# The recurrent layer as one block: x blocks first, gate blocks beside the first ten units, output in another order

## The chip, the cores and the metric

One NeuronCore of a Trainium2 chip runs the kernel. Each engine (TensorE or PE, VectorE or DVE, ScalarE or ACT, GpSimd or POOL, SyncE or SP) works through its own list of instructions in order, and they meet only at semaphores. The metric is the time of one execution on the device in microseconds; the median of three runs before the change is 4291.94 us (4291.45 to 4293.98).

## What is computed

A two-layer trunk over 512 latent tokens and 256 context tokens of width 1024. Layer 0 is a gated and attending mixer, then a mixer of experts that gathers two rows of a table for each of 128 choices of each token. Layer 1 is a recurrent block followed by the same kind of expert mixer on the latent tokens. Only the recurrent block is touched:

```
z = h @ w_in; zc = hc @ w_in                      # 1024 -> 2 x 1280
gate, xr = z[..., :D_RNN], z[..., D_RNN:]
xr = centred_dwconv(xr, conv_w, conv_b)            # and the context's
for d in range(2):                                 # forward, backward
    r = sigmoid(xb @ wa[d] + ba[d]); i = sigmoid(xb @ wx[d] + bx[d])
    a = exp(-8 r softplus(-lam)); u = sqrt(1 - a*a) * i * xr
    h_seq = scan(a, u)                             # the latent scan starts from the context's end
y = (gelu(gate) * (h_seq[0] + h_seq[1])) @ w_out
x = x + g1 * y
```

The 1280 channels are ten blocks of 128 (RB = 10), and wa and wx act inside one block.

## The kernel before, in words

`trunk` runs its stages one after another: modulation, mixer of layer 0, experts, `mixer_rg_stage` (L1132), experts. A stage is a block of instruction lists, one for each engine, and the next begins when all engines have left it. Channels lie on the 128 partitions, tokens (256 + 512) along the free dimension.

The recurrent layer is two such blocks. `rg_input_part` (L1147) normalises and transposes the tokens into `hT`, then projects the ten x blocks (L1259): weights in a ring of six (`W`, L1185), results in four PSUM banks (`MM`), copied by ScalarE into `raw` (L1204), and convolved by VectorE into `XC` (L1239, L1241). After a block's last matmul TensorE waits for its own semaphore and raises `block_done`, which lets SyncE refill the slot. The gate matrices `wg` are loaded behind the tenth x block.

`rg_scan_part` (L1269) has twenty units: a unit is one block in one direction. The order is blocks 0 to 4 forward, 0 to 4 backward, 5 to 9 forward, 5 to 9 backward, so there are four groups of five. For a unit TensorE makes two products of 772 columns (L1341) into a ring of three PSUM pairs (`ps`), ScalarE takes Sigmoids of them (L1380, L1385; each raises `ri_taken`) and a Tanh (L1390), GpSimd multiplies by `XC` (L1409). After five units ScalarE does five Exps (L1397) and five Sqrts (L1399), GpSimd a second product (L1413), and VectorE the rest: a product (L1425), the context scan (L1433 or L1436), the latent scan (L1434 or L1437) and, backward, the sum (L1443) and the product with the gate (L1445, `y_done`). From the second group on the first Sigmoid of a unit waits for the scan of the unit five earlier (`scanned`), because they share the tiles `A`, `Mm` and `IX`.

The ten gate blocks (L1328, weights in a ring of three, L1314) are projected in pairs: two before unit 0, two after each group of five units. ScalarE takes each pair from PSUM with a Gelu (L1369) at the start of a group and after the last. At the end the output projection (L1358) does, after all ten `y_done`, the left 512 columns for the four token tiles and then the right; VectorE scales and adds each result (L1456, L1458). The left half of `w_out` goes over `hT` once the gates are done (L1317), the right half over `big` once all units are scanned (L1319).

The job order that matters on TensorE before the change:

```
for b in range(2):
    project_gate(b)
for u, (b, d) in enumerate(units):
    ...                        # two products, ring of three
    if u % NBG == NBG - 1:
        for b in range(2 * (u // NBG) + 2, 2 * (u // NBG) + 4):
            project_gate(b)
pe.wait_ge(y_done, RB)
```

Of the kernel before, what the change touches and what calls it, by code (L numbers as in the profile page):

```python
# [24 lines left out]
P = 128  # L25
TILE = 64
D = 1024
# [1104 lines left out]
def mixer_rg_stage(nc, io, mod_dram, X, ident, eps):  # L1132

    with ExitStack() as outer:
        mo = Pool(nc, outer, "rg")
        XC = mo.sb("XC", [P, RB, XCW])
        G = mo.sb("G", [P, RB, SEQ])
        wg = mo.sb("wg", [P, 4, RB, P])
        g1 = mo.sb("g1", [P, D])
        hT = mo.sb("hT", [P, DC, TOK])  # L1140
        cl, cl2 = mo.sb("cl", [P, 2, RB]), mo.sb("cl2", [P, 2, RB])
        ba, bx = mo.sb("ba", [P, 2, RB]), mo.sb("bx", [P, 2, RB])
        rg_input_part(nc, io, mod_dram, X, ident, eps, hT, XC, G, wg, g1, cl, cl2, ba, bx)
        rg_scan_part(nc, io, X, hT, XC, G, wg, g1, cl, cl2, ba, bx)


def rg_input_part(nc, io, mod_dram, X, ident, eps, hT, XC, G, wg, g1, cl, cl2, ba, bx):  # L1147

    RING = 6
    with ExitStack() as ctx:  # L1150
        m = Pool(nc, ctx, "rgi")
        normbc = m.sb("normbc", [P, 5 * D])
        hN = m.sb("hN", [P, 2, D])
        W = m.sb("W", [P, RING, DC, P])
        raw = m.sb("raw", [P, 2, RAWW])
# [3 lines left out]
        TR = m.ps("TR", [P, 2, D])  # L1159
        MM = m.ps("MM", [P, 4, 512])  # L1160
# [3 lines left out]
        small_in, late_in = m.sem("small_in"), m.sem("late_in")  # L1164
        mm_ready, mm_free, conv_done, dve_step, e_ready = (
            m.sem(x) for x in ("mm_ready", "mm_free", "conv_done", "dve_step", "e_ready")
        )
        block_done, zeros, abs_ready = m.sem("block_done"), m.sem("zeros"), m.sem("abs_ready")

        with nc.Block() as block:  # L1170

            @block.sync
            def _(sp):
# [6 lines left out]
                w = io["rg_w_in"][0].rearrange("(c p) n -> p c n", p=P)  # L1180
                for b in range(RB):
                    c0 = DR + b * P
                    if b >= RING:
                        sp.wait_ge(block_done, b - RING + 1)
                    sp.dma_start(W[:, b % RING, :, :], w[:, :, c0 : c0 + P]).then_inc(w_in[b % RING], 16)  # L1185
                sp.dma_start(wg[:], io["rg_gatesT"]).then_inc(late_in, 16)
                sp.dma_start(g1[:], mod_dram[1, 1, 2].partition_broadcast(P)).then_inc(late_in, 16)
                sp.wait_ge(late_in, 32)

            @block.scalar  # L1190
            def _(act):
# [6 lines left out]
                for b in range(RB):  # L1198
                    if b >= 2:
                        act.wait_ge(conv_done, b - 1)  # L1200
                    for part, (r0, n) in enumerate(((RAW_CTX, CTX), (RAW_LAT, SEQ))):
                        job = 2 * b + part
                        act.wait_ge(mm_ready, job + 1)
                        nc.scalar.copy(raw[:, b % 2, r0 : r0 + n], MM[:, job % 4, 0:n]).then_inc(mm_free, 1)  # L1204

            @block.vector
            def _(dve):
                st = Steps(dve, dve_step)
                nc.vector.memset(raw[:], 0.0).then_inc(zeros, 1)
                norm.vector(nc, dve, st)  # L1210
                dve.wait_ge(small_in, 16 * 5)


# [17 lines left out]

# [3 lines left out]
                for b in range(RB):  # L1235
                    y, x = XC[:, b, :], raw[:, b % 2, :]
                    dve.wait_ge(mm_free, 2 * b + 2)
# [9 lines left out]

            @block.tensor
            def _(pe):
# [319 lines left out]
```

## Time and profile before

| | us |
|---|---|
| median of three runs | 4291.94 |
| the profiled execution | 4295.2 |
| its span | 4293.4 |
| recurrent layer in it | 2531.36 to 2943.15 |
| normalising and transposing | to 2561.65 |
| ten x blocks on TensorE | 2561.65 to 2672.30 |
| first gate pair | 2681.76 to 2697.7 |
| twenty units, to VectorE's last product | 2697.7 to 2870.16 |
| output projection | 2870.22 to 2942.35 |

The span is the time from the first instruction to the last of one profiled execution; all positions are microseconds from its start. A line of the trace in order of time gives the start, how long the group of instructions lasted, the engine, the line of the kernel, output and input tiles, the count, and in square brackets how long the engine had been idle before it and what released it. A matmul of 32-bit floats stands as two instructions. The granted clock is that of TensorE, as a share of 2.4 GHz.

### The profile page before, as it was taken

To read this page: it belongs to the slowest core of one execution; us is meant where nothing else is said; L and a number is where in the kernel's file an instruction comes from. 1 tells how busy PE (TensorE), PEld (TensorE's weight loads), DVE (VectorE), ACT (ScalarE), POOL (GpSimd) and SP (SyncE) were. 2 spreads that over 40 slices of the span, in tenths; PEclk is the share of its full clock that TensorE was granted. 3 is DMA by queue.
4 is the path that set the end of the run, shared out by engine and by line. 5 is a ranking of instruction groups with operands and counts; after the bars stand their busy time and mean duration, and the time that the engine had idled before them with its cause. 6 is when DMAs were issued, how large, how long until landed. Compare 5 with 4: busy or idle time off the path is not lost. (4 is left out here: it accounts for less than half of the span.)

```text
span 4293.4 us, 44802 instructions
## 1 busy us (share of the span) xinstructions
PE 2815.9 (66%) x15696; PEld 1165.6 (27%) x15696; DVE 2599.5 (61%) x5783; ACT 1202.1 (28%) x3845; POOL 1596.1 (37%) x1324
## 2 busy tenths in 40 slices
PE   3698956766666666656655558866766566665554
PEld 0355533322222222222211125433332222221111
DVE  1227268876676676676664453553887666766544
ACT  0112133332222222222222220631333222222222
POOL 0000034445444444444444410431444444444443
PEclk8799978888877778888887779988898888788777
DMA  9510099999999999999999961115999999999998
GB/s 400 227 40 1 1 376 416 408 416 419 419 415 416 411 413 419 419 412 418 416 411 420 420 248 61 32 54 220 419 412 412 417 418 417 413 419 418 411 420 349
DMA packets 226706, 1465.34 MB, mean 341 GB/s; under 512 B 23632, under 2 KB 46416, under 8 KB 59184
## 3 DMA queue, kind: packets, MB, share of 16 engines
q0 software_dynamic: 184320, 1342.26, 75.8%
q1 hardware_dynamic: 42160, 120.22, 7.3%
q8 instruction: 124, 2.03, 0.2%
q14 instruction: 102, 0.84, 0.0%
HBM read 1460.19 MB, written 2.20 MB: 341 GB/s over the span
## 5 line engine op out<-in xcount | busy, mean ns | idle before, releaser
L1121 PE MATMUL peer_psY<-peer_UV,peer_diag 64*64 64x512 f32 x10240 | 1687.2, 788 | 1192.3 <-ACT peer_diag L851 1190.6
L794 POOL DMA_INDIRECT peer_UV<-in_peer_uv,peer_experts x1280 | 1510.3, 1180 | 2410.7 <-PE peer_psY L1121 1592.5
L1026 DVE CUSTOM_DVE_ANT_0 peer_UV<-peer_UV,peer_h 128x1024 f32<-128x1024 f32 x1280 | 1564.5, 1224 | 1004.7 <-DMA peer_UV<-in_peer_uv,peer_experts 1001.2
L1121 PEld LDWEIGHTS peer_psY<-peer_UV,peer_diag 64*64 64x64 f32 x10240 | 398.0, 160 | 2324.9 <-ACT peer_diag L851 1885.6
L833 ACT ACTIVATE peer_act_out<-peer_dots 128x2 f32<-128x2 f32 x640 | 130.4, 204 | 2094.8 <-DVE peer_dots L1026 2094.0
L851 ACT ACTIVATE peer_diag<-all_fold,peer_wgt 128x64 f32<-128x64 f32 x1280 | 375.4, 340 | 20.9
L1079 PEld LDWEIGHTS peer_psq<-peer_hT,peer_wq 128*128 128x128 f32 x2560 | 326.7, 211 | 113.0 <-issue 92.0
L1079 PE MATMUL peer_psq<-peer_hT,peer_wq 128*128 128x128 f32 x2560 | 341.9, 297 | 18.2 <-DMA peer_wq<-in_peer_wq 15.7
L841 ACT ACTIVATE peer_wgt<-peer_act_out,peer_gate 128x1 f32<-128x1 f32 x1280 | 307.0, 286 | 21.6 <-ACT peer_act_out L833 0.2
L1409 POOL TENSOR_TENSOR rgs_big<-rgs_big,rg_XC 128x772 f32<-128x772 f32 x20 | 41.9, 2097 | 227.7 <-ACT rgs_big L1385 227.7
L1259 PE MATMUL rgi_MM<-rg_hT,rgi_W 128*128 128x256 f32 (+1 forms) x320 | 108.0, 497 | 3.8 <-PE rgi_MM L1259 2.5
L200 PE MATMUL mod_acc<-mod_W,mod_sT 128*2 128x512 f32 x384 | 55.8, 745 | 82.5 <-DMA mod_W<-in_mod_wT 82.5
L1026 DVE DVE_READ_ACCUMULATOR2_ANT peer_dots<- 128x1 f32 x1280 | 105.2, 82 | 0.0
L187 DVE TENSOR_TENSOR mod_bias<-mod_acc,mod_bias 2x512 f32<-2x512 f32 x24 | 16.5, 687 | 118.1 <-PE mod_acc L200 117.5
L1341 PE MATMUL rgs_ps<-rg_XC,rg_wg 128*128 128x386 f32 x160 | 63.5, 551 | 28.1 <-ACT rgs_A L1380 28.1
L1425 DVE SCALAR_TENSOR_TENSOR rgs_big<-rgs_A,rgs_big 128x772 f32<-128x772 f32 x20 | 31.4, 1569 | 81.4 <-POOL rgs_big L1413 81.4
L1328 PE MATMUL rgs_psG<-rg_hT,rgs_WG 128*128 128x512 f32 x160 | 73.2, 618 | 9.5 <-DMA rgs_WG<-in_rg_w_in 9.5
L1259 PEld LDWEIGHTS rgi_MM<-rg_hT,rgi_W 128*128 128x128 f32 x320 | 61.7, 195 | 49.7 <-issue 43.3
L822 ACT COPY peer_qT<-peer_psq 128x256 f32<-128x256 f32 x80 | 29.7, 371 | 152.7 <-PE peer_psq L1079 152.7
L555 PE MATMUL ab_MM<-ab_hT,ab_WB 128*128 128x384 f32 x192 | 63.7, 486 | 0.0
L804 ACT ACTIVATE peer_UV<-all_X 128x1024 f32<-128x1024 f32 x10 | 10.4, 1042 | 185.1 <-PEq L110 185.1
L1091 PEld LDWEIGHTS peer_psS<-peer_keys,peer_qT 128*128 128x128 f32 x320 | 42.0, 191 | 66.4 <-issue 66.4
(189 smaller groups left out, 2319.0 us busy)
## 6 DMA issues: line engine op xcount, KB each, us to landing
mod_W<-in_mod_wT SPq DMA_DIRECT2D x24, 2048.0 KB, 23.2
peer_UV<-in_peer_uv,peer_experts POOLq DMA_INDIRECT x1280, 11.1
peer_wq<-in_peer_wq SPq DMA_DIRECT2D x2, 7168.0 KB, 26.9
rgi_W<-in_rg_w_in SPq DMA_DIRECT2D x10, 512.0 KB, 7.1
rgs_WG<-in_rg_w_in SPq DMA_DIRECT2D x10, 512.0 KB, 3.8
ab_WA<-in_ab_w_in SPq DMA_DIRECT2D x1, 4096.0 KB, 17.9
ab_WB<-in_ab_w_in SPq DMA_DIRECT2D x1, 4096.0 KB, 27.3
ab_WA<-in_ab_w_out SPq DMA_DIRECT2D x1, 4096.0 KB
```

Source lines behind the costliest of these rows:

```text
L200: ins = nc.tensor.matmul(acc[held(c), t % 2, :], sT[:, :, k], W[:, t % 2, c, k, :], start=(k == 0), stop=(k == DC - 1),)
L555: ins = nc.tensor.matmul(out, W[:, c, c0 : c0 + P], hT[:, c, h * HT : (h + 1) * HT], start=(c == 0), stop=(c == DC - 1))
L794: pool.indirect_dma_start(UV[:, g % RING, :], None, uv_tab, bass.IndirectOffsetOnAxis(ap=experts[:, j % 2, s : s + 1], axis=0)).then_inc(u ...
L833: st.then(nc.scalar.activation(act_out[:, a : a + 2], dots[:, a : a + 2], ACT.Gelu_apprx_tanh))
L841: nc.scalar.activation(wgt[:, a + i : a + i + 1], act_out[:, a + i : a + i + 1], ACT.Copy, scale=gate[:, j % 2, hd, k : k + 1],)
L851: nc.scalar.activation(diag[:, g % DIAGS, :], fold[:], ACT.Copy, scale=wgt[:, a + i : a + i + 1]).then_inc(diag_ready, 1)
L1026: nc.vector.tensor_tensor_reduce(UV[:, r, 0:D], UV[:, r, 0:D], h[:, j % 2, :], 1.0, 0.0, ALU.mult, ALU.add, dots[:, g % DOTS : g % DOTS + ...
L1079: ins = nc.tensor.matmul(psq[:, c % 2, s, :], wq[:, k, c0 : c0 + P], hT[:, j % 2, k, :], start=(k == 0), stop=(k == DC - 1),)
L1121: ins = nc.tensor.matmul(psY[held, j % 2, i, :], diag[rows, g % DIAGS, :], UV[rows, g % RING, D + PART * c : D + PART * c + PART], start=( ...
L1259: ins = nc.tensor.matmul(MM[:, job % 4, 0 : a1 - a0], W[:, b % RING, k, :], hT[:, k, a0:a1], start=(k == 0), stop=(k == DC - 1),)
L1328: ins = nc.tensor.matmul(psG[:, b % 2, :], WG[:, b % WG_RING, k, :], hT[:, k, CTX:TOK], start=(k == 0), stop=(k == DC - 1))
L1341: ins = nc.tensor.matmul(ps[:, job % 3, h, 0:HALF], wg[:, 2 * k + d, b, :], XC[:, b, h * HALF : (h + 1) * HALF], start=True, stop=True,)
```

## The change

The two blocks become one. Gone are the end of the first block, the second ring of weights and the separate loads. In the one block:

- TensorE projects the ten x blocks and goes straight on to unit 0; behind each of units 0 to 9 it projects one gate block (`follows`). All twenty projections share one ring of four weight slots (`W`) and two PSUM banks (`psG`, in place of `MM` with four). `block_done` follows each gate block as well.
- The gate matrices `wg` are loaded behind the fourth x block.
- ScalarE copies each gate block from PSUM into `G`, after the Tanh of the unit that it stands behind (`take`), and applies the Gelu later, in place, five at a time: before groups 2 and 3 (`gelus`).
- Both halves of `w_out` and `g1` are requested when the twentieth block is projected; they go over `hT` and over the ring and `raw` (`late`).
- The output goes by token tile, both halves of its columns in turn. The first four outputs take their first five channel blocks before any of the last five (`output(n, 0, NBG)`), and each channel block waits for its own `y_done`.
- The host lays `rg_w_in` and `rg_w_out` out so that each load reads one contiguous run for each partition. Tiles of the normalisation share memory with tiles of the scans.

```
+        big = m.sb("big", [P, 2 * NBG * XCW])
+        Mm, IX = (
+            big[:, s * NBG * XCW : (s + 1) * NBG * XCW].rearrange("p (i t) -> p i t", i=NBG) for s in range(2)
+        )
+        normbc = big[:, 0 : 5 * D]
+        hN = big[:, 5 * D : 7 * D].rearrange("p (b d) -> p b d", b=2)
+        late = m.sb("late", [P, RING * D + 2 * RAWW])
+        W = late[:, 0 : RING * D].rearrange("p (r k n) -> p r k n", r=RING, k=DC)
+        raw = late[:, RING * D :].rearrange("p (b t) -> p b t", b=2)
+        flat = hT[:].rearrange("p c t -> p (c t)")
+        W_half = [x[:, 0 : RB * 512].rearrange("p (k n) -> p k n", k=RB) for x in (flat, late)]
+        g1 = flat[:, RB * 512 : RB * 512 + D]
...
+        ps, psG = m.ps("ps", [P, 3, 2, 512]), m.ps("psG", [P, 2, 512])
+        TR = ps[:, 0:2, :, :].rearrange("p a b c -> p a (b c)")
...
+        first = [("x", b) for b in range(RB)]
+        follows = {u: ("g", u) for u in range(RB)}
+        blocks = first + [follows[u] for u in range(RB)]
+        turn_of = {kb: n for n, kb in enumerate(blocks)}
+        jobs = [
+            (kind, b, part) for kind, b in blocks for part in ((0, 1) if kind == "x" else (1,))
+        ]
+        job_of = {j: n for n, j in enumerate(jobs)}
...
-                w = io["rg_w_in"][0].rearrange("(c p) n -> p c n", p=P)
-                for b in range(RB):
-                    c0 = DR + b * P
-                    if b >= RING:
-                        sp.wait_ge(block_done, b - RING + 1)
-                    sp.dma_start(W[:, b % RING, :, :], w[:, :, c0 : c0 + P]).then_inc(w_in[b % RING], 16)
-                sp.dma_start(wg[:], io["rg_gatesT"]).then_inc(late_in, 16)
-                sp.dma_start(g1[:], mod_dram[1, 1, 2].partition_broadcast(P)).then_inc(late_in, 16)
-                sp.wait_ge(late_in, 32)
+                for n, (kind, b) in enumerate(blocks):
+                    if n >= RING:
+                        sp.wait_ge(block_done, n - RING + 1)
+                    src = io["rg_w_inT"][b + (RB if kind == "x" else 0)].rearrange("p (k n) -> p k n", k=DC)
+                    sp.dma_start(W[:, n % RING, :, :], src).then_inc(w_in[n % RING], 16)
+                    if n == RING - 1:
+                        sp.dma_start(wg[:], io["rg_gatesT"]).then_inc(wg_in, 16)
+                sp.wait_ge(block_done, len(blocks))
+                sp.dma_start(W_half[0], io["rg_w_outT"][0].rearrange("p (k n) -> p k n", k=RB)).then_inc(wout_in, 16)
+                sp.dma_start(g1, mod_dram[1, 1, 2].partition_broadcast(P)).then_inc(wout_in, 16)
+                sp.wait_ge(conv_done, RB)
+                sp.dma_start(W_half[1], io["rg_w_outT"][1].rearrange("p (k n) -> p k n", k=RB)).then_inc(wout_in, 16)
+            @block.tensor
+            def _(pe):
+                def project(kind, b):
+                    n = turn_of[kind, b]
+                    pe.wait_ge(w_in[n % RING], 16 * (n // RING + 1))
+                    for part in (0, 1) if kind == "x" else (1,):
+                        a0, a1 = span[part]
+                        job = job_of[kind, b, part]
+                        if job >= 2:
+                            pe.wait_ge(mm_free, job - 1)
+                        for k in range(DC):
+                            ins = nc.tensor.matmul(
+                                psG[:, job % 2, 0 : a1 - a0], W[:, n % RING, k, :], hT[:, k, a0:a1],
+                                start=(k == 0), stop=(k == DC - 1),
+                            )
+                        ins.then_inc(mm_ready, 1)
+                    pe.wait_ge(mm_ready, job + 1)
+                    pe.sem_inc(block_done, 1)
+                norm.tensor(nc, pe)
+                pe.wait_ge(norm.hT_ready, 2 * NT)
+                for kind, b in first:
+                    project(kind, b)
+                pe.wait_ge(wg_in, 16)
+                for u, (b, d) in enumerate(units):
+                    pe.wait_ge(conv_done, b + 1)
+                    for k in range(2):
+                        job = 2 * u + k
+                        if job >= 3:
+                            pe.wait_ge(ri_taken, job - 2)
+                        for h in range(2):
+                            ins = nc.tensor.matmul(
+                                ps[:, job % 3, h, 0:HALF], wg[:, 2 * k + d, b, :], XC[:, b, h * HALF : (h + 1) * HALF],
+                                start=True, stop=True,
+                            )
+                        ins.then_inc(ri_ready, 1)
+                    if u in follows:
+                        project(*follows[u])
+                pe.wait_ge(ri_taken, 2 * len(units))
+                pe.wait_ge(mm_free, len(jobs))
+                pe.wait_ge(wout_in, 16 * 3)
+                def output(n, k0, k1):
+                    t, h = n // 2, n % 2
+                    for k in range(k0, k1):
+                        if n < 4:
+                            pe.wait_ge(y_done, k + 1)
+                        ins = nc.tensor.matmul(
+                            out_banks[n % 4], G[:, k, t * P : (t + 1) * P], W_half[h][:, k, :],
+                            start=(k == 0), stop=(k == RB - 1),
+                        )
+                    return ins
+                for n in range(4):
+                    output(n, 0, NBG)
+                for n in range(2 * LT):
+                    if n >= 4:
+                        pe.wait_ge(x_done, n - 3)
+                    output(n, NBG if n < 4 else 0, RB).then_inc(out_ready, 1)
...
+                def take(kind, b):
+                    for part in (0, 1) if kind == "x" else (1,):
+                        job = job_of[kind, b, part]
+                        act.wait_ge(mm_ready, job + 1)
+                        if kind == "x":
+                            if b >= 2:
+                                act.wait_ge(conv_done, b - 1)
+                            r0, n = ((RAW_CTX, CTX), (RAW_LAT, SEQ))[part]
+                            nc.scalar.copy(raw[:, b % 2, r0 : r0 + n], psG[:, job % 2, 0:n]).then_inc(mm_free, 1)
+                        else:
+                            nc.scalar.copy(G[:, b, :], psG[:, job % 2, :]).then_inc(mm_free, 1)
+                def gelus(g):
+                    for b in range(g * NBG, (g + 1) * NBG):
+                        act.wait_ge(mm_free, job_of["g", b, 1] + 1)
+                        nc.scalar.activation(G[:, b, :], G[:, b, :], ACT.Gelu_apprx_tanh).then_inc(gelu_done, 1)
...
+                for kind, b in first:
+                    take(kind, b)
+                act.wait_ge(small_in, 16 * 5)
+                for g0 in range(0, len(units), NBG):
+                    if g0 >= 2 * NBG:
+                        gelus(g0 // NBG - 2)
+                    for i in range(NBG):
+                        u = g0 + i
+                        b, d = units[u]
+                        act.wait_ge(ri_ready, 2 * u + 1)
+                        if u >= NBG:
+                            act.wait_ge(scanned, u - NBG + 1)
+                        nc.scalar.activation(
...
+                        nc.scalar.activation(Mm[:, i, :], A[:, i, :], ACT.Tanh, scale=cl[:, d, b : b + 1]).then_inc(
+                            th_ready, 1
+                        )
+                        if u in follows:
+                            take(*follows[u])
...
+                dve.wait_ge(wout_in, 16 * 3)
                 for n in range(2 * LT):
-                    h, t = n // LT, n % LT
+                    t, h = n // 2, n % 2
...
+    w = inp["rg_w_in"][0].reshape(DC, P, 2 * RB, P)
+    io["rg_w_inT"] = f(w.transpose(2, 1, 0, 3).reshape(2 * RB, P, D))
+    w = inp["rg_w_out"][0].reshape(RB, P, 2, 512)
+    io["rg_w_outT"] = f(w.transpose(2, 1, 0, 3).reshape(2, P, RB * 512))
```

## Rows read from the trace of the kernel before

**Rows 1.** The page: its row of DMA load, and the chain that ended last.

```profile
DMA  9510099999999999999999961115999999999998
...
DMA 17%; PE 6%; DVE 5%; ACT 2%; issue 1%; POOL 0%; DVEq 0%; SPq 0%; ACTq 0%; POOLq 0%
```

**Rows 2.** In order of time, TensorE: x blocks, first gate pair, units, next pair.

```profile
2650.88 10.56 PE L1259 MATMUL rgi_MM<-rg_hT,rgi_W 128*128 128x256 f32 x32 [0.31 <-PE rgi_MM L1259]
2661.74 10.56 PE L1259 MATMUL rgi_MM<-rg_hT,rgi_W 128*128 128x256 f32 x32 [0.31 <-PE rgi_MM L1259]
2681.76 16.11 PE L1328 MATMUL rgs_psG<-rg_hT,rgs_WG 128*128 128x512 f32 x32 [9.46 <-DMA rgs_WG<-in_rg_w_in]
2697.70 13.15 PE L1341 MATMUL rgs_ps<-rg_XC,rg_wg 128*128 128x386 f32 x40
2710.69 13.89 PE L1328 MATMUL rgs_psG<-rg_hT,rgs_WG 128*128 128x512 f32 x32
```

**Rows 3.** In order of time, SyncE's queue: gate weights and both output halves.

```profile
2677.76 118.62 SPq L1314 DMA_DIRECT2D rgs_WG<-in_rg_w_in  x10
2845.18 0.37 SPq L1317 DMA_DIRECT2D rg_hT<-in_rg_w_out  x1
2868.74 0.37 SPq L1319 DMA_DIRECT2D rgs_big<-in_rg_w_out  x1
```

**Rows 4.** In order of time, ScalarE: last x copy, group 0, start of group 1.

```profile
2672.34 0.58 ACT L1204 COPY rgi_raw<-rgi_MM 128x512 f32<-128x512 f32 x1 [6.44 <-PE rgi_MM L1259]
...
2691.04 0.60 ACT L1369 ACTIVATE rg_G<-rgs_psG 128x512 f32<-128x512 f32 x1 [11.99 <-PE rgs_psG L1328]
2697.91 0.60 ACT L1369 ACTIVATE rg_G<-rgs_psG 128x512 f32<-128x512 f32 x1 [6.27 <-PE rgs_psG L1328]
...
2712.64 1.28 ACT L1397 ACT_TABLE_LOAD   x1
...
2729.92 1.28 ACT L1380 ACT_TABLE_LOAD   x1 [4.23 <-DVE rgs_HF L1434]
2731.22 0.90 ACT L1380 ACTIVATE rgs_A<-rgs_ps,rg_ba 128x772 f32<-128x772 f32 x1
```

**Rows 5.** In order of time, TensorE: start of the output projection.

```profile
2870.22 27.76 PE L1358 MATMUL rgs_ps<-rg_hT,rg_G 128*128 128x512 f32 x60 [25.07 <-DVE rg_G L1445]
```

**Rows 6.** In order of time, VectorE: products of blocks 5 and 9, last output.

```profile
2851.99 0.69 DVE L1445 TENSOR_TENSOR rg_G<-rg_G,rgs_back 128x512 f32<-128x512 f32 x1
...
2869.47 0.69 DVE L1445 TENSOR_TENSOR rg_G<-rg_G,rgs_back 128x512 f32<-128x512 f32 x1
...
2940.94 0.69 DVE L1456 TENSOR_TENSOR rgs_scan_ctx<-rgs_psG,rg_g 128x512 f32<-128x512 f32 x1 [7.17 <-PE rgs_psG L1358]
```

**Rows 7.** In order of time, TensorE: what group 1's first Sigmoid lets go.

```profile
2732.17 2.86 PE L1341 MATMUL rgs_ps<-rg_XC,rg_wg 128*128 128x386 f32 x8 [3.69 <-ACT rgs_A L1380]
```

**Rows 8.** Stretches: start:end, length, busy by engine, granted clock, DMA share, GB/s.

```profile
2575.00:2672.00 97.00, 94.52 (x288) 53.75 (x287) 33.76 (x36) 8.32 (x18) 0.00 (x0) 1.00 0.15 54
2682.00:2688.00 6.00, 6.00 (x10) 2.53 (x11) 0.00 (x0) 0.00 (x0) 0.00 (x0) 0.66 0.49 116
2870.00:2874.00 4.00, 3.78 (x5) 1.70 (x6) 0.17 (x1) 0.00 (x0) 0.00 (x0) 0.53 0.89 336
```

**Rows 9.** In order of time, ScalarE: group 1's end, Gelus, last Sigmoid.

```profile
2750.30 1.28 ACT L1397 ACT_TABLE_LOAD   x1
...
2760.97 1.28 ACT L1369 ACT_TABLE_LOAD   x1
2762.26 1.08 ACT L1369 ACTIVATE rg_G<-rgs_psG 128x512 f32<-128x512 f32 x2
2767.55 1.28 ACT L1380 ACT_TABLE_LOAD   x1 [4.20 <-DVE rgs_back L1437]
...
2830.90 0.90 ACT L1385 ACTIVATE rgs_big<-rgs_ps,rg_bx 128x772 f32<-128x772 f32 x1
```

More of the change, by code:

```diff
@@ new lines, in _ @@
+                act.wait_ge(small_in, 16 * 5)
[9 more added lines that the diff above has]
+                        nc.scalar.activation(
+                            A[:, i, :].rearrange("p (a k) -> p a k", a=2), ps[:, 2 * u % 3, :, 0:HALF], ACT.Sigmoid,
+                            bias=ba[:, d, b : b + 1],
+                        ).then_inc(ri_taken, 1)
+                        act.wait_ge(ri_ready, 2 * u + 2)
+                        nc.scalar.activation(
+                            IX[:, i, :].rearrange("p (a k) -> p a k", a=2), ps[:, (2 * u + 1) % 3, :, 0:HALF], ACT.Sigmoid,
+                            bias=bx[:, d, b : b + 1],
+                        ).then_inc(ri_taken, 1)
+                        act.wait_ge(ri_taken, 2 * u + 1)
+                        nc.scalar.activation(Mm[:, i, :], A[:, i, :], ACT.Tanh, scale=cl[:, d, b : b + 1]).then_inc(
+                            th_ready, 1
+                        )
+                        if u in follows:
+                            take(*follows[u])
+                    for i in range(NBG):
+                        b, d = units[g0 + i]
+                        act.wait_ge(th_ready, g0 + i + 1)
+                        nc.scalar.activation(A[:, i, :], A[:, i, :], ACT.Exp, scale=cl2[:, d, b : b + 1]).then_inc(a_ready, 1)
+                    for i in range(NBG):
+                        nc.scalar.activation(Mm[:, i, :], Mm[:, i, :], ACT.Sqrt, scale=-1.0).then_inc(sqrt_ready, 1)
@@ new lines, in _ @@
+            @block.gpsimd
+            def _(pool):
+                for g0 in range(0, len(units), NBG):
+                    for i in range(NBG):
+                        b, d = units[g0 + i]
+                        pool.wait_ge(ri_taken, 2 * (g0 + i) + 2)
+                        nc.gpsimd.tensor_tensor(IX[:, i, :], IX[:, i, :], XC[:, b, :], ALU.mult).then_inc(gx_ready, 1)
+                    for i in range(NBG):
+                        pool.wait_ge(gx_ready, g0 + i + 1)
+                        pool.wait_ge(sqrt_ready, g0 + i + 1)
+                        nc.gpsimd.tensor_tensor(IX[:, i, :], IX[:, i, :], Mm[:, i, :], ALU.mult).then_inc(in_ready, 1)
@@ L1246, in _ @@
                     ins.then_inc(conv_done, 1)
-            @block.tensor
-            def _(pe):
-                norm.tensor(nc, pe)
-                pe.wait_ge(norm.hT_ready, 2 * NT)
-                for b in range(RB):
-                    pe.wait_ge(w_in[b % RING], 16 * (b // RING + 1))
-                    for part, (a0, a1) in enumerate(((0, CTX), (CTX, TOK))):
-                        job = 2 * b + part
-                        if job >= 4:
-                            pe.wait_ge(mm_free, job - 3)
-                        for k in range(DC):
-                            ins = nc.tensor.matmul(
-                                MM[:, job % 4, 0 : a1 - a0], W[:, b % RING, k, :], hT[:, k, a0:a1],
-                                start=(k == 0), stop=(k == DC - 1),
-                            )
-                        ins.then_inc(mm_ready, 1)
-                    pe.wait_ge(mm_ready, job + 1)
-                    pe.sem_inc(block_done, 1)
@@ L1445, in scan @@
                         nc.vector.tensor_tensor(G[:, b, :], G[:, b, :], out, ALU.mult).then_inc(y_done, 1)
+                for b in range(RB):
+                    convolve(b)
                 for u in range(len(units)):
```

192 lines of the change are left out of this document (29 added, 163 removed).

## Prediction

> **What bounds the kernel now.** I read the page first: its chain of work that ended last and its row of DMA load [rows 1]. Nearly all that is listed belongs to the expert stages, which gather from memory with the DMA engines over nine tenths busy; the change touches neither of them. In the row of DMA load there is a trough of five slices, of some 107 us each, in the second half: part of it is the recurrent layer, the stretch from 2531 to 2943 us. There the trace in order of time decides, engine by engine, and I look for one thing: which wait ends last at each hand-over.
>
> The stretch has five parts. Normalising runs to 2561.6. Ten x blocks, each projected in 10.87 us, make TensorE the bound until 2672.30 (2661.74 + 10.56) [rows 2]. Then comes a hole: the block ends, SyncE issues the first gate load at 2677.76 [rows 3], TensorE stands idle for 9.46 us and projects two gate blocks from 2681.76 to 2697.7, and only then come the first units [rows 2]. In the scan part a ring of ScalarE, GpSimd and VectorE sets the pace: after each group of five units the Sigmoids of the next wait for a scan, as the 4.23 us before the table load at 2729.92 show [rows 4]. The other eight gate blocks lie on TensorE while ScalarE is in Exp and Sqrt, and nobody waits for them. Last comes the output projection: TensorE is the bound from 2870.22, just after VectorE's last product [rows 5, 6], until 2940.94 [rows 6]. The second half of the weights was issued at 2868.74 [rows 3] and is needed only after 34 us of work on the first half, so no weight load is waited for there.
>
> **The hole.** It goes. After the last x block TensorE needs only the 0.31 us that it spends between blocks (10.87 less 10.56) [rows 2], so unit 0 starts at 2672.61. Gone from the front are 9.46 us of idleness and two gate blocks, 16 us. The gate weights come in the same ring as the x weights; a slot is refilled three blocks ahead, about 29 us, and a load of this size was waited for by TensorE for four microseconds (2677.76 to 2681.76) [rows 2, 3], so I cost the loads at nothing. Ring 4 for 6 and gate tables behind the fourth load: nothing for the same reason; without that cover each late load would cost its 4 us.
>
> **Two PSUM banks for four in the projections.** Job j waits for the copy of job j-2. The copy takes 0.58 us [rows 4] and lies beside a job of at least 3.7 us (10.56 less the 6.87 of the larger job). Cost nothing; without cover 0.6 us a job.
>
> **The gate blocks beside the first ten units.** Now each of units 0 to 9 is followed on TensorE by one gate block. A unit takes 2.60 us (2697.70 to 2710.69 is five) [rows 2]; a gate block 6.87 us (the Gelus start at 2691.04 and 2697.91) [rows 4], 16 instructions of 0.429; and 0.31 us between blocks. The period is 9.78 us. ScalarE's three activations for a unit end well inside it, so TensorE becomes the bound. ScalarE copies gate block 4 before the Exps of group 0, because it is in order: at 2672.61 + 5 x 9.78 - 0.31 the block is done, plus 0.04 and a copy of 0.59, so the Exp load starts at 2721.8. It started at 2712.64 [rows 4]: 9.2 us later, though the hole is gone.
>
> From there to the release of the next Sigmoids nothing changes (Exp, Sqrt, product on GpSimd, first scan): 17.28 us, 2712.64 to 2729.92 [rows 4], so 2739.1, the Sigmoid 1.30 later [rows 4], and TensorE 0.95 after that Sigmoid's start (2731.22 to 2732.17) [rows 4, 7]: 2741.4. TensorE meanwhile has done unit 5, gate block 5 and the first half of unit 6 at 2672.61 + 6 x 9.78 + 1.30 = 2732.6. The second half needs a PSUM pair that unit 5's Sigmoid gives back, and behind this wait are queued gate blocks 6 to 9. So TensorE idles 8.8 us in the middle of its now longest run of work. Then come 1.30 + 6.87 + 0.31, three periods of 9.78, less the last 0.31: 37.5 us.
>
> **The clock after the idle stretch.** After 9.5 us idle the two gate blocks took 16.11 us for 13.89 later on [rows 2], 2.2 more; the granted clock was 0.66 in 2682 to 2688, between the levels of 1.2 and 2.4 GHz, and 1.00 in the busy 97 us before [rows 8]. After the 25 us ahead of the output it was 0.53 [rows 8]. For this idle stretch of 8.8 us, and for the start of the output, I add 2.1 us each, between zero and 4.2. Block 9 is then done at 2781.0, copied at 2781.65, and the Exp load of group 1 starts there. It started at 2750.30 [rows 9]: **31.35 us later.**
>
> The Trainium skill, "TensorE: Matmul & The Clock Gate", section "A second HAM failure mode: psum-queue depth-cycling", says that small idle gaps between matmul groups that cycle through PSUM banks can make the clock swing between its two levels. By it the sum would be about 15 us higher, and it is a rival below; the row of 97 us at 1.00, with the same 0.31 us gaps, speaks against it [rows 8].
>
> **The rest of the scans.** From the Exp load of group 1 to VectorE's last product (2869.47 + 0.69 = 2870.16) are 119.86 us [rows 6, 9]. They move as they are. Five Gelus now stand where two stood, at 2760.97: table load 1.28, five at 0.54 (1.08 for two), so they end 4.0 us after 2760.97, with the next Sigmoid's load at 2767.55: 2.6 us of cover left [rows 9]. Without it they would cost 1.6 us each time, twice. The end of the scans: 2901.5.
>
> **The output.** Before, 80 calls of two instructions, 160 x 0.429 = 68.6, took 70.72 us (2870.22 to 2940.94) [rows 5, 6], 2.1 of it slow clock. Now both halves of the weights are requested after gate block 9, near 2781, and are long there. The first five of ten products of outputs 0 to 3 (20 calls, 17 us) run from about 2863, when the last Sigmoid is done (2830.90 + 0.90 [rows 9], moved by 31.35), while VectorE still scans. Of the other half of output 0, four calls hide between VectorE's products, which come 4.37 us apart ((2869.47 - 2851.99) / 4) [rows 6]. After the last are left 1 + 15 + 40 = 56 calls of 0.858, 48.05, and 2.1 of slow clock: 50.15. **Saved: 20.6 us.** Loading the weights earlier is worth nothing by itself, since the second half was never waited for; what pays is the order, which lets 24 calls run ahead.
>
> **The sum.** 31.35 - 20.6 = +10.8 us. The profiled execution took 4295.2 us, of which 4293.4 the span; it becomes 4306.0. The median of the runs is 4291.94, 3.3 lower; with the same shift it is **4302.7 us**, 0.25% slower. The edges of the clock terms give 4298.5 (none) and 4306.9 (twice); with 1 us for the cost of block boundaries 4297.5 to 4308. About 0.2%, 8.6 us, is what a measurement of this kernel can tell from no change; the forecast is just beyond it.
>
> **Rivals.**
> - *Gate blocks 6 to 9 don't hold group 1.* If they fell wholly under ScalarE's waits, as blocks 2 to 9 do now, only the 9.2 us of group 0 stay: 9.2 - 20.6 = -11.4, 4280.5 us, faster. For it: before, eight blocks cost nothing. Against it: group 1's Sigmoids and Tanhs span only 20.4 us (2729.92 to 2750.30) [rows 4, 9], and TensorE has 37.5 us of work in their place.
> - *The clock swings in the dense part.* If each of the nine later periods had a slow stretch of about 2 us, some 18 more: the stall hides one or two of those that fall before it, so near +15: 4318 us. It decides from where the 0.31 us gaps no longer leave the clock at 2.4 GHz. Against it the row of 1.00.
> - *The partial output does not hide.* If the waits on the output banks or weights kept TensorE from starting before the last product, 24 calls (20.6 us) come back and the result is 4291.94 + 31.35 = 4323 us. For it: three banks are the units' own; against: the last Sigmoid ends 38 us before the last product, and the weights are requested some 120 us before.
> - *Almost a draw.* The clock terms vanish and the chain of 17.28 us, or the step from block to block, comes out some microseconds shorter than its row: 4292 to 4298 us.
>
> **How the numbers follow.** Forecast 0.66, faster rival 0.08, draw 0.12, clock 0.08, no hidden output 0.04, others 0.02. The range that leaves out no more than two in ten starts at the draw and ends beyond the doubled clock terms: 4290 to 4312. Slower by over 0.2% (above 4300.5): four fifths of the forecast's case and the two slower rivals, 0.64. Faster by over 0.2% (under 4283.4): 0.09. The rest, 0.27, is within 0.2%.
>
> **What would show it.** Unit 0's matmuls at about 2672.6 with no idle stretch; gate copies on ScalarE 9.8 us apart with TensorE as releaser; Exp loads near 2722 and 2782; about 9 us of TensorE idle near 2733, released by a Sigmoid; VectorE idle for about 30 us before group 1's first scan; the last product near 2901.5 and the last output step near 2952. It is wrong if the second Exp load comes before 2775, if the granted clock sags between 2743 and 2781 beyond its first microseconds, or if more or fewer than 56 output calls follow the last product.

## The result, and the profile after

The kernel before took 4291.87 us (median of 9 runs, 4289.24 to 4296.77), the changed kernel **4305.76 us** (median of 9 runs, 4303.52 to 4307.42): ratio 1.0033, interval 1.0024 to 1.0041. The change makes the kernel 13.9 us slower; the forecast was 4302.7, 10.8 slower than before. The profiled execution of the changed kernel took 4307.2 us, its span 4305.4.

I take the recurrent layer from SyncE's first issue in it to its first issue in the next stage: 411.8 us before (2531.36 to 2943.15), 426.4 after (2529.22 to 2955.62). First TensorE in order of time, around the first two groups of units (columns: start, duration, engine, line, operation and tile, count, idle time before it and what ended that).

```profile
2671.45 2.84 PE L1253 MATMUL rg_ps<-rg_XC,rg_wg 128*128 128x386 f32 x8 [0.30 <-PE rg_psG L1233]
...
2691.31 2.83 PE L1253 MATMUL rg_ps<-rg_XC,rg_wg 128*128 128x386 f32 x8 [0.30 <-PE rg_psG L1233]
2693.98 7.03 PE L1233 MATMUL rg_psG<-rg_hT,rg_late 128*128 128x512 f32 x16
2701.32 2.83 PE L1253 MATMUL rg_ps<-rg_XC,rg_wg 128*128 128x386 f32 x8 [0.30 <-PE rg_psG L1233]
...
2741.16 2.94 PE L1253 MATMUL rg_ps<-rg_XC,rg_wg 128*128 128x386 f32 x4 [8.29 <-ACT rg_A L1318]
2743.89 8.41 PE L1233 MATMUL rg_psG<-rg_hT,rg_late 128*128 128x512 f32 x16
```

Unit 0 follows the last x block after 0.30 us: the hole of 9.46 us and the gate pair behind it [rows 2] are gone. The later blocks stand 10.0 us apart (2691.31 to 2701.32). TensorE's one long wait in this stretch, 8.29 us, ends at a Sigmoid in the middle of unit 6. ScalarE, in order of time, at both group ends:

```profile
2671.18 0.58 ACT L1292 COPY rg_late<-rg_psG 128x512 f32<-128x512 f32 x1 [6.49 <-PE rg_psG L1233]
...
2721.06 0.58 ACT L1294 COPY rg_G<-rg_psG 128x512 f32<-128x512 f32 x1 [5.14 <-PE rg_psG L1233]
2721.66 1.28 ACT L1336 ACT_TABLE_LOAD   x1
...
2738.91 1.28 ACT L1318 ACT_TABLE_LOAD   x1 [6.59 <-DVE rg_HF L1407]
...
2782.36 0.58 ACT L1294 COPY rg_G<-rg_psG 128x512 f32<-128x512 f32 x1 [5.14 <-PE rg_psG L1233]
2782.96 1.28 ACT L1336 ACT_TABLE_LOAD   x1
...
2794.93 2.71 ACT L1299 ACTIVATE rg_G<-rg_G 128x512 f32<-128x512 f32 x5
2800.20 1.28 ACT L1318 ACT_TABLE_LOAD   x1 [2.57 <-DVE rg_back L1410]
```

The Exps of group 0 start, with their table load, at 2721.66, those of group 1 at 2782.96, each behind a gate copy for which ScalarE waited 5.14 us. Counted from the last x copy (2671.18 here, 2672.34 in [rows 4]) the first is 50.48 - 40.30 = 10.2 us later than before, the second 111.78 - 77.96 = 33.8 us [rows 4, 9]. What that costs VectorE ahead of group 1's first product, the kernel before first, then the changed one:

```profile
2760.07 2.49 DVE L1425 SCALAR_TENSOR_TENSOR rgs_big<-rgs_A,rgs_big 128x772 f32<-128x772 f32 x1 [12.41 <-POOL rgs_big L1413]
```

```profile
2792.73 2.48 DVE L1398 SCALAR_TENSOR_TENSOR rg_big<-rg_A,rg_big 128x772 f32<-128x772 f32 x1 [37.57 <-POOL rg_big L1351]
```

Then the output, VectorE and TensorE in order of time, one fence for each:

```profile
2902.12 0.69 DVE L1418 TENSOR_TENSOR rg_G<-rg_G,rg_back 128x512 f32<-128x512 f32 x1
...
2953.32 0.69 DVE L1432 TENSOR_TENSOR rg_scan_ctx<-rg_psG,rg_hT 128x512 f32<-128x512 f32 x1 [7.17 <-PE rg_psG L1269]
```

```profile
2864.48 4.56 PE L1269 MATMUL rg_ps<-rg_hT,rg_G 128*128 128x512 f32 x10 [2.13 <-ACT rg_big L1323]
...
2898.50 2.07 PE L1269 MATMUL rg_ps<-rg_hT,rg_G 128*128 128x512 f32 x2 [2.29 <-DVE rg_G L1418]
2902.87 2.08 PE L1269 MATMUL rg_ps<-rg_hT,rg_G 128*128 128x512 f32 x2 [2.30 <-DVE rg_G L1418]
2904.73 5.63 PE L1269 MATMUL rg_ps<-rg_late,rg_G 128*128 128x512 f32 x10
```

The partial sums start at 2864.48, 24 of 80 calls lie ahead of the last product, and from the end of that product (2902.12 + 0.69 = 2902.81) to the last output multiplication are 50.51 us; it was 70.78 (2870.16 to 2940.94 [rows 6]). So the layer gains 20.3 at its end and loses 33.8 ahead of it: +13.5, near the 13.9 of the medians. (The layers of the two profiles differ by 14.6; the other 1.0 lies ahead of the last x copy, in a front that varies from profile to profile.) The clock by stretches (start and end, length, busy us of PE, PEld, DVE, ACT and POOL with counts, granted clock, DMA share, GB/s):

```profile
2671.00:2731.00 60.00, 58.33 (x145) 26.87 (x144) 3.75 (x4) 27.15 (x33) 10.58 (x6) 1.00 0.17 53
2741.00:2745.00 4.00, 3.84 (x6) 2.10 (x7) 3.93 (x4) 2.23 (x5) 1.82 (x1) 0.50 0.00 0
2750.00:2783.00 33.00, 31.79 (x79) 14.50 (x78) 5.01 (x6) 10.28 (x14) 5.45 (x3) 1.00 0.00 0
2885.00:2903.00 18.00, 7.49 (x9) 1.93 (x9) 17.26 (x21) 0.00 (x0) 0.00 (x0) 0.54 0.00 0
```

It is at full speed through both dense stretches, and at half speed behind the wait and in the thin calls between VectorE's last products.

### The profile page after: what moved, and what is told of

Same layout as the page of the kernel before. It is cut to its first block and busy times, and to the rows that moved or that the text cites. A ratio compares the mean times of both kernels' runs of the same rounds, so it can differ in the third digit from the quotient of the medians.

```text
span 4305.4 us, 44825 instructions
## 1 busy us (share of the span) xinstructions
PE 2825.3 (66%) x15696; PEld 1164.7 (27%) x15696; DVE 2598.6 (60%) x5783; ACT 1203.4 (28%) x3851; POOL 1598.4 (37%) x1324
## 5 line engine op out<-in xcount | busy, mean ns | idle before, releaser
L1233 PE MATMUL rg_psG<-rg_hT,rg_late 128*128 128x512 f32 (+1 forms) x480 | 180.1, 533 | 3.9 <-PE rg_psG L1233 2.7
L1347 POOL TENSOR_TENSOR rg_big<-rg_big,rg_XC 128x772 f32<-128x772 f32 x20 | 40.6, 2032 | 252.9 <-ACT rg_big L1323 252.9
L1233 PEld LDWEIGHTS rg_psG<-rg_hT,rg_late 128*128 128x128 f32 x480 | 93.2, 196 | 87.1 <-issue 78.2
L1253 PE MATMUL rg_ps<-rg_XC,rg_wg 128*128 128x386 f32 x160 | 67.7, 575 | 53.5 <-ACT rg_A L1318 50.3
L1398 DVE SCALAR_TENSOR_TENSOR rg_big<-rg_A,rg_big 128x772 f32<-128x772 f32 x20 | 31.4, 1568 | 116.7 <-POOL rg_big L1351 116.7
L1091 PE MATMUL peer_psS<-peer_keys,peer_qT 128*128 128x128 f32 x320 | 57.6, 304 | 1.1 <-ACT peer_qT L822 1.1
L1351 POOL TENSOR_TENSOR rg_big<-rg_big 128x772 f32<-128x772 f32 x20 | 43.7, 2216 | 38.6 <-ACT rg_big L1338 38.6
## 6 DMA issues: line engine op xcount, KB each, us to landing
peer_UV<-in_peer_uv,peer_experts POOLq DMA_INDIRECT x1280, 11.1
```

The costliest lines, as they stand in the source:

```text
L1091: ins = nc.tensor.matmul(psS[:, c % 2, s, :], qT[:, c % 2, s, :], keys[:, 2 * hd + s, :], start=True, stop=True)
L1233: ins = nc.tensor.matmul(psG[:, job % 2, 0 : a1 - a0], W[:, n % RING, k, :], hT[:, k, a0:a1], start=(k == 0), stop=(k == DC - 1),)
L1253: ins = nc.tensor.matmul(ps[:, job % 3, h, 0:HALF], wg[:, 2 * k + d, b, :], XC[:, b, h * HALF : (h + 1) * HALF], start=True, stop=True,)
```

## The experiments

The theory: the gate blocks beside units 5 to 9 hold up group 1, and that costs more than the new order of the output gives back. The rivals to be told apart: the loss is in the five copies ahead of the Exps, or in the slow clock, or in the ring and banks that the units' neighbours share; and the gain is in the early weights, not in the order. What the host's new layout of the weights does was not run apart.

The runs were taken in three groups, on three chips, and the kernel before was run in each: 4294.26 us in the group of x1 to x4, 4292.36 in that of x5 to x8, 4292.81 in that of x9 and x10, and 4291.87 beside the changed kernel. So two kernels of different groups are compared by their distances from it; that of the changed kernel is +13.9. The intervals of the ratios are 4 to 7 us to either side, so a term of a few microseconds is read from the traces, counted from the last x copy.

### x1_old_output: the changed kernel with the output of before

```diff
-                def output(n, k0, k1):
-                    t, h = n // 2, n % 2
...
+                pe.wait_ge(y_done, RB)
+                for n in range(2 * LT):
+                    h, t = n // LT, n % LT
```

> The changed kernel with the output projection as before: all ten products first, left columns for four tiles, then right; both halves of the weights are still loaded early. Theory (the order pays, the early loads pay nothing): 80 calls follow the last product instead of 56, so 20 us slower than the changed kernel, near 4326 us, and the scans untouched. Rival (the early loads are what pays): no change, 4306 us.

Measured: 4328.15 us, ratio 1.0077 (1.0060 to 1.0094). That is 33.9 above the kernel before, so 20.0 above the changed kernel, as the theory had it. TensorE, start of the output:

```profile
2905.52 27.86 PE L1270 MATMUL rg_ps<-rg_hT,rg_G 128*128 128x512 f32 x60 [40.57 <-DVE rg_G L1412]
```

The weights are loaded as early as in the changed kernel and the output takes as long as before: 70.96 us from the end of the last product (2905.38) to the last multiplication at 2976.34. Early loading by itself gives nothing; it is the order that gives.

### x8_before_new_order: the kernel before with the new order alone

```diff
-                pe.wait_ge(y_done, RB)
                 pe.wait_ge(ri_taken, 2 * len(units))
...
+                for n in range(4):
+                    output(n, 0, NBG)
```

> The kernel before, with one change: the left half's four outputs take their first five products as soon as the left half of the weights has landed (2854.6 us in the trace of before) instead of after the last product; right half as before. Theory (the order alone pays, without joining the blocks or loading earlier): 20 calls, 17 to 19 us, start 15.6 us before the last product, so 60 calls remain after 2873.8: 15.5 us less than before. Rival (the gain needs both halves of the weights early): under 5 us.

Measured: 4279.07 us, ratio 0.9973 (0.9961 to 0.9984), 13.3 less than before, where 15.5 were expected. TensorE at the start of the output:

```profile
2854.03 15.66 PE L1358 MATMUL rgs_ps<-rg_hT,rg_G 128*128 128x512 f32 x30 [9.40 <-DMA rg_hT<-in_rg_w_out]
2869.53 4.46 PE L1358 MATMUL rgs_psG<-rg_hT,rg_G 128*128 128x512 f32 x10
```

Here the weights come as in the kernel before, and TensorE waits 9.40 us for them. The twenty partial calls run 4 us past the last product (2869.64), so the output stretch is 55.9 us (2869.64 to 2925.52), 14.9 less than before, where the changed kernel has 50.5. The order pays in either kernel; the early weights are what lets it pay in full, some 5 us.

### x4_beside_group0_only: five blocks beside group 0, the rest in the waits

```diff
-        follows = {u: ("g", u) for u in range(RB)}
+        follows = {0: [0], 1: [1], 2: [2], 3: [3], 4: [4], 9: [5, 6], 10: [7], 14: [8, 9]}
+        copies = {"tanh": {0: [0], 1: [1], 2: [2], 3: [3], 4: [4], 10: [7]}, "exp": {1: [5], 2: [8]}, "sqrt": {1: [6], 2: [9]}}
```

> The changed kernel with gate blocks 0 to 4 beside units 0 to 4 as they are, but 5 and 6 after unit 9, 7 after unit 10, 8 and 9 after unit 14. Theory: the cost of group 1 goes, 44.05 us from its first table load to its Exp load against 20.4 before the change, 23.7 us: near 4282 us; group 0 keeps its 11 us. Rival (the idle stretch only moves, or the blocks cost again where they are put): above 4295 us.

Measured: 4284.53 us, ratio 0.9979 (0.9970 to 0.9989). ScalarE's table loads at the two ends of group 1's Sigmoids:

```profile
2736.30 1.28 ACT L1319 ACT_TABLE_LOAD   x1 [6.59 <-DVE rg_HF L1413]
...
2756.68 1.28 ACT L1337 ACT_TABLE_LOAD   x1
```

They are 20.38 us apart as before (2729.92 to 2750.30 [rows 4, 9]), and 44.05 in the changed kernel (2738.91 to 2782.96). This kernel is 9.7 us faster than the kernel before, where the changed kernel is 13.9 slower: five gate blocks moved from beside group 1 are worth 23.6 us by the medians and turn the change into a gain. The traces give 21.7 from the last x copy to the last output multiplication (260.43 us for 282.14): the 23.7 are gained at group 1, and 1.5 of them are lost again between its Exp load and the last product (121.35 us for 119.85), where copies of the moved blocks now stand. This is the theory's main step, shown.

### x2_copies_late: only the copies of blocks 4 and 9 behind the Exps

```diff
-                        if u in follows:
-                            take(*follows[u])
+                        for b in copies["tanh"].get(u, ()):
+                            take("g", b)
...
+                    for b in copies["exp"].get(g0 // NBG, ()):
+                        take("g", b)
```

> The changed kernel with only two copies moved: ScalarE takes gate blocks 4 and 9 from PSUM after the five Exps of their group, not before. Theory (ScalarE stands before the Exps for TensorE's gate block, in order): each group's Exps start 5.7 us earlier (a Tanh ended at 2715.9, the Exp load began at 2721.7), the idle stretch of TensorE shrinks by as much, together 11.4 us less than the changed kernel, near 4294 us. Rival (TensorE's sum of work is the bound and the place of a copy is nothing): 4306 us.

Measured: 4297.02 us, ratio 1.0009 (0.9999 to 1.0018). The plain difference from the changed kernel's median is 8.7 us; by the distances from the kernel before (2.8 and 13.9) it is 11.1, where 11.4 were expected, and the traces give 11.4 from the last x copy to the last multiplication (270.74 us for 282.14). The Exps of group 0 start at 2715.62 and those of group 1 at 2770.47: counted from the last x copy 5.7 and 12.2 us earlier than in the changed kernel. The two copies now stand between Exp and Sqrt, in the chain to the first scan, at 0.56 us each, and the clock still drops (granted 0.57 in 2735 to 2739). TensorE there:

```profile
2735.61 2.94 PE L1255 MATMUL rg_ps<-rg_XC,rg_wg 128*128 128x386 f32 x4 [3.06 <-ACT rg_A L1319]
2738.34 7.19 PE L1235 MATMUL rg_psG<-rg_hT,rg_late 128*128 128x512 f32 x16
```

So the last block of each group, for whose copy the Exps waited, makes up some 11 us of the loss; the four ahead of it make the rest.

### x7_keep_clock: nine extra matmuls in TensorE's wait

```diff
+                        if u == NBG + 1 and k == 1:
+                            pe.wait_ge(mm_free, job_of["g", NBG - 1, 1] + 1)
+                            for c in range(9):
+                                nc.tensor.matmul(
+                                    psG[:, job_of["g", NBG + 1, 1] % 2, :], wg[:, 0, 0, :], hT[:, c % DC, CTX:TOK],
+                                    start=True, stop=True,
+                                )
```

> The changed kernel with nine matmuls whose results are overwritten, in TensorE's idle stretch inside unit 6, 7.7 us of work in 8.3 us of waiting. Theory (the idle stretch costs TensorE the clock for the first microseconds after it): the second half of unit 6 and gate block 6 take 1.46 and 7.03 us instead of 2.94 and 8.41, 2.9 us less, near 4303 us. Rival (the slow start comes from something else, such as the wait itself): no change, or slower by what the added work overhangs.

Measured: 4303.57 us, ratio 1.0026 (1.0016 to 1.0037). TensorE at the same place:

```profile
2732.29 7.89 PE L1253 MATMUL rg_psG<-rg_hT,rg_wg 128*128 128x512 f32 x18
2740.76 1.57 PE L1260 MATMUL rg_ps<-rg_XC,rg_wg 128*128 128x386 f32 x4 [0.58 <-ACT rg_A L1325]
2742.16 7.03 PE L1233 MATMUL rg_psG<-rg_hT,rg_late 128*128 128x512 f32 x16
```

With the wait filled, half unit and gate block take 1.57 and 7.03 us, for 2.94 and 8.41: 2.8 us in the trace. The medians give 2.7 (11.2 above the kernel before for 13.9), which is within their intervals; the rows show it. The cost is not the same in every execution: in the traces of x1 and x5, with the same wait, the gate block behind it took 8.05 and 8.02 us, not 8.41, which makes 2.4 us. It is a small part of the 33.8.

### x3_gates_in_waits: all ten blocks where ScalarE is in Exp and Sqrt

```diff
-        follows = {u: ("g", u) for u in range(RB)}
+        follows = {4: [0, 1], 5: [2], 9: [3, 4], 10: [5], 14: [6, 7], 15: [8], 19: [9]}
```

> The changed kernel with the gate blocks moved on TensorE: two after unit 4, one after unit 5, two after 9, one after 10, two after 14, one after 15, one after 19; copies after the Exps, after the Sqrts, or after the Tanh of units 5, 10, 15; Gelus of blocks 8 and 9 after the last Sqrts. One block for the layer, ring, banks, loads and output order stay. Theory (only the place of the gate blocks costs): nobody waits for them; the first Sigmoid comes 23.3 us earlier in the layer than before the change (145.1 us after its start for 168.5) and the scans keep their length, the output takes 20.3 us less: 43.6 us less than before, near 4248 us. Rival (joining the blocks, two PSUM banks or the shared ring cost): stays above 4290 us.

Measured: 4258.38 us, ratio 0.9918 (0.9901 to 0.9934); ten microseconds above the expectation. The first fence is TensorE ahead of the output, the second VectorE's last product and last output multiplication:

```profile
2803.67 7.64 PE L1235 MATMUL rg_psG<-rg_hT,rg_late 128*128 128x512 f32 x16
2828.91 6.15 PE L1271 MATMUL rg_ps<-rg_hT,rg_G 128*128 128x512 f32 x10 [17.61 <-DMA rg_late<-in_rg_w_outT]
```

```profile
2843.20 0.69 DVE L1424 TENSOR_TENSOR rg_G<-rg_G,rg_back 128x512 f32<-128x512 f32 x1
...
2899.48 0.69 DVE L1438 TENSOR_TENSOR rg_scan_ctx<-rg_psG,rg_hT 128x512 f32<-128x512 f32 x1 [7.16 <-PE rg_psG L1271]
```

The scans end early, but the output weights, which take the memory of `hT` and of the gate weights, are requested only behind the tenth gate block, at 2811.43. TensorE waits 17.61 us for them, and then all 80 calls run in one row. Only fifteen of them end before the last product does (2843.89), where the changed kernel has 24 ahead of it, so the output takes 55.6 us for 50.5: 5 of the ten microseconds. Another 2.4 are the distance of this group's kernel before from the 4292 that the expectation started from; the rest stays open. I had moved the blocks without following the load that waits for the last of them. The one block, the shared ring and the two banks are as in the changed kernel here, and the kernel is 36 us faster than before: they are not what costs.

### x5_eight_banks: the changed kernel with partial sums of all eight outputs

```diff
-        out_banks = [ps[:, 0, 0, :], ps[:, 1, 0, :], ps[:, 2, 0, :], psG[:, 0, :]]
+        out_banks = [ps[:, a, c, :] for a in range(3) for c in range(2)] + [psG[:, 0, :], psG[:, 1, :]]
...
-                for n in range(4):
+                for n in range(2 * LT):
                     output(n, 0, NBG)
```

> The changed kernel with the output projection in eight PSUM banks: all eight outputs take their first five products before any takes the rest. Theory (what follows the last product is counted in calls): 40 calls, 34 us, lie in the 38 us from the last Sigmoid to the last product, 36 calls follow instead of 56, and TensorE has no slow clock there: 17 and 2 us less, near 4286 us. Rival (VectorE's scaling and adding of eight outputs, or the products' order, becomes the bound): 4300 us or more.

Measured: 4287.89 us, ratio 0.9991 (0.9981 to 1.0001). From the end of the last product (2900.25) to the last multiplication (2932.59) are 32.3 us for 50.5: the order can give 38 us, not 20. The thin calls with waits between them are gone, and the half-speed clock with them: TensorE is busy for all 18 us of 2885 to 2903, at a granted clock of 1.00 for the changed kernel's 0.54.

### x6_both: eight banks and the blocks of x3

> The gate blocks in the waits and the eight banks together. Theory (the two costs lie in different stretches and add up): 4258.4 less 19.6, near 4239 us. Rival (with gate block 9 behind the last unit the weights land too late for 40 calls before the last product): 4245 to 4258 us.

Measured: 4255.65 us, ratio 0.9916 (0.9899 to 0.9932), the same as x3 within the runs. The theory that the two gains add up missed by 17 us, and its rival came out. Its edit is that of x3 and x5 together. TensorE ahead of the output:

```profile
2830.96 6.40 PE L1270 MATMUL rg_ps<-rg_hT,rg_G 128*128 128x512 f32 x10 [17.54 <-DMA rg_late<-in_rg_w_outT]
```

The same wait decides: the output takes 55.8 us behind the last product, as in x3, and nothing of the eight banks' 18 us is left where the weights come late.

### x9 and x10: the last gate block behind unit 15, with four banks and with eight

```diff
-        follows = {u: ("g", u) for u in range(RB)}
+        follows = {4: [0, 1], 5: [2], 9: [3, 4], 10: [5], 12: [6], 14: [7, 8], 15: [9]}
+        copies = {"tanh": {5: [2], 10: [5], 12: [6], 15: [9]}, "exp": {0: [0], 1: [3], 2: [7]}, "sqrt": {0: [1], 1: [4], 2: [8]}}
+        gelu_at = {2: [0, 1, 2, 3, 4], 3: [5, 6, 7, 8], 4: [9]}
```

> x3 put the ten gate blocks into the waits between the groups but finished the last of them behind unit 19, so the output weights were requested at 2811.43 and TensorE stood still 17.61 us for them. Here the blocks stand behind units 4, 4, 5, 9, 9, 10, 12, 14, 14 and 15, so that the last is done near 2793 and the weights can land before the last Sigmoid ends. The theory (the price of the change is where the gate blocks stand, and x3 missed by its late weights alone): the scans end as in x3, 25.5 us earlier than in the kernel before relative to the layer's start, and the output stretch is the 50.5 us of the changed kernel in place of 70.8; together -45.8 against before, 4292 - 46 = 4246 (4243 to 4252). A rival (four gate blocks behind units 12 to 15 hold up the last two groups, as blocks 6 to 9 held up group 1): each of the blocks at 12 and 15 then adds up to 7 us, so 4253 to 4262, and VectorE is idle ahead of a scan of the last groups. A second rival (the weights still come late): TensorE waits for a DMA after the last unit's matmuls and the calls run in one row, 4256 to 4262, as in x3.

> x9 with all eight outputs in PSUM banks of their own, so that the partial sums of blocks 0 to 4 of all eight, not of four, lie beside the last products. x5 measured that alone: 32.3 us from the last product to the last output step in place of 50.5. If the weights land in time, the theory gives x9's time less 18: 4228 (4224 to 4235), ratio near 0.985. If TensorE still waits for the weights, all 80 calls stand behind that wait and the eight banks are worth little, as in x6: 4247 to 4256. If the forty partial calls (34 us by 0.86 us each) are longer than the window from the weights' landing to the last product, the rest of them is added: up to 10 us, 4228 to 4238.

Measured: x9 4250.22 us, ratio 0.9899 (0.9882 to 0.9915); x10 **4231.27 us**, ratio 0.9854 (0.9838 to 0.9871). Both lie in the ranges expected. (x9 is 42.6 us below the kernel before, not 45.8: the expectation counted the scans of x3 from the start of the layer, and 2.6 us of that were x3's shorter front.) TensorE of x9, the blocks behind unit 14 and the start of the output:

```profile
2763.41 7.03 PE L1235 MATMUL rg_psG<-rg_hT,rg_late 128*128 128x512 f32 x16
2770.73 7.11 PE L1235 MATMUL rg_psG<-rg_hT,rg_late 128*128 128x512 f32 x16 [0.30 <-PE rg_psG L1235]
2778.14 2.83 PE L1255 MATMUL rg_ps<-rg_XC,rg_wg 128*128 128x386 f32 x8 [0.30 <-PE rg_psG L1235]
...
2806.20 6.12 PE L1271 MATMUL rg_ps<-rg_hT,rg_G 128*128 128x512 f32 x10 [1.32 <-DMA rg_late<-in_rg_w_outT]
```

And VectorE of x10, the last product and the last output multiplication:

```profile
2844.03 0.69 DVE L1421 TENSOR_TENSOR rg_G<-rg_G,rg_back 128x512 f32<-128x512 f32 x1
...
2877.25 0.69 DVE L1435 TENSOR_TENSOR rg_scan_ctx<-rg_psG,rg_hT 128x512 f32<-128x512 f32 x1 [2.88 <-PE rg_psG L1270]
2877.97 0.69 DVE L1437 TENSOR_TENSOR all_X<-all_X,rg_scan_ctx 128x512 f32<-128x512 f32 x1
```

Of the 17.5 us that TensorE waited for the weights 1.3 are left. In x10 the output takes 32.5 us from the end of the last product (2844.72 to 2877.25), 38.3 less than before; the last product ends 174.15 us after the last x copy, where it was 197.82, so the part ahead of it brings 23.7. Together that is 61.9, and the medians give 61.5. x10 is 1.5% faster than the kernel before, where the change made it 0.3% slower: the parts of the change are good, and the place of ten gate blocks decided its sign.

## Why the prediction came out

The mechanism came out as it was put, in place and in order; the shift was 10.8 us forecast and 13.9 measured, and two of the terms were mis-sized, both too small, so that no error hid another. By the prediction's own steps:

- **The hole and the banks**: unit 0 at 2671.45, 0.30 us behind the last x block; no x or gate block waits for a load or a bank in that stretch. Held.
- **The gate blocks beside the units**: forecast 9.78 us apart, measured 10.0. *This step is mis-sized.* It took a gate block as 6.87 us, the distance of two Gelus, plus the 0.31 us between x blocks. But that idle time begins at the end of the block's row (7.03 us in the changed kernel), not at the next block's turn, so 0.15 us was counted nowhere: x9's two gate blocks in a row are 7.32 apart (2763.41 to 2770.73), not 7.18. The rest, 0.07, is a unit that takes 2.67 us up to the gate block (2691.31 to 2693.98), not 2.60. Over the periods ahead of the first Exps it adds 1.0 us (10.2 for 9.2), over those behind the wait some 0.7.
- **The wait**: 8.29 us for 8.8, released by a Sigmoid, in unit 6; the chain from the Exp load to the Sigmoid load 17.25 us for 17.28. Held.
- **The clock**: forecast 2.1 us behind the wait; measured 2.8 (x7; 2.4 in the traces of x1 and x5). *Mis-sized too*, by 0.7, within the bounds of 0 to 4.2. In the output it is in the 50.51 us for 50.15.
- **Group 1**: 31.35 us forecast; 33.8 measured, 31.35 + 1.0 + 0.7 + 0.7. From there to the last product 119.85 us for 119.86, with the five Gelus hidden and 2.57 us of cover for 2.6. One sign that the sum did not use was off: VectorE's idle time ahead of group 1's first product was put at about 30 us and is 37.57. It had been 12.41 before, and it grows by the 33.8 us less the 8.7 by which group 0's own scans end later.
- **The output**: 20.3 us saved for 20.6, and x1 shows that the early weights alone give nothing. To the sentence that they are worth nothing by themselves x8 adds what it left unsaid: with the new order they are worth 5 us.
- **The rivals**: that blocks 6 to 9 don't hold group 1 fell with the second Exp load at 2782.96. The draw fell with the chain of 17.25 us, a period longer than forecast and not shorter, and the clock's 2.8 us. That the partial output doesn't hide fell with its start at 2864.48. That the clock swings in the dense part fell with 1.00 in 2671 to 2731 and in 2750 to 2783. The Trainium skill, "TensorE: Matmul & The Clock Gate", section "A second HAM failure mode: psum-queue depth-cycling", describes, for a kernel in bf16, such a swing where matmul groups cycle through PSUM banks with small idle gaps. This trace disagrees: with two banks in turn and gaps of 0.30 us the granted clock stays at 1.00.

## What to carry to other kernels

Work that fills a hole is only free where the engine it is put on is idle: sum the period of the engine that takes it over before moving it, and put the blocks where the engine that waits for it has other work (here some 22 us between the same blocks beside group 1 and in its waits). Before moving the last reader of a buffer, follow the load that waits for it: the same load of weights cost nothing in the changed kernel, and in x3 and x6 TensorE's 17.5 us of waiting for it left 55.6 and 55.8 us of output where 50.5 and 32.3 had been measured. And a period is measured from start to start of the same pair of instructions; a duration from one row and an idle time from another don't add up to it.

## What the runs showed that I had not expected

- An idle time of 3.06 us (x2) was followed by the same slow half unit (2.94 us for 1.57) as one of 8.29 us, and the next block took 7.19 for 7.03, where it took 8.41 behind the longer one.
- The front of the layer is not steady to a microsecond. In the kernels whose front is the same as that of the change, the first unit starts between 138.65 (x3) and 142.23 us (the changed kernel) after SyncE's first issue; so I count from the last x copy, not from the start of the layer, and a difference of up to 3.6 us between the layers of two single profiles can come from the front alone.
- Between its thin calls at the end TensorE works at half speed: two matmuls in 2.08 us at a granted clock of 0.54. With eight banks this stretch is filled and these waits are gone, which is part of why the fuller order gives more than the calls it moves.
